# Three tiles of the recurrent projection at the start, diagonals in two fp32r parts, scans in another order, and the second slab of x in two halves

### What does this kernel compute?

```python
h = rmsnorm(x, norm_in_g)                       # x: 1024 tokens x 1024
z = einsum('bsd,de->bse', h, w_in)
q_lat, kv_lat, k_rope, g_mla, x_rnn, g_rnn = split(z)   # 256, 128, 32, 512, 512, 512
# attention half: latent queries and keys, rope, chunk-causal softmax over all 8 heads
y_mla = chunk_causal_attention(q_full, k_full, v)
# recurrent half
xr = causal_depthwise_conv(x_rnn, conv_w, conv_b)
r = sigmoid(xr @ w_a + b_a); i = sigmoid(xr @ w_x + b_x)     # 8 blocks of 64
log_a = -8 * r * softplus(-lru_param); a = exp(log_a)
u = sqrt(clip(1 - exp(2 * log_a), 1e-12)) * (i * xr)
h_t = a_t * h_{t-1} + u_t                        # associative scan over tokens
y = concat([rmsnorm(y_mla) * silu(g_mla), rmsnorm(y_rnn) * silu(g_rnn)])
return rmsnorm(x + y @ w_out, final_norm_g)
```

### Which lines change?

- Tile 2 of slabs 0 and 1 is projected in `x_early` beside tiles 0 and 1. The first weight pieces of these two slabs have 384 columns instead of 256 (192 KB instead of 128), and the rest of the weights comes in three transfers instead of two. Tile 2 takes banks 4 and 5, so all squares of slabs 1 to 7 share banks 6 and 7, and a square waits for the addition of the one before it.
- 1/rms is split into rstd_h and rstd_l (both VectorE). ScalarE makes the diagonals of the high part, VectorE those of the remainder, and TensorE spreads them in two fp32r products a half instead of one fp32 product.
- Slab 1 of x is transferred and rounded in two halves of 512 tokens, each with a semaphore of its own.
- On VectorE, scan 1 moves behind the first two row maxima; the halves of scan 3 follow the roundings T 2 and T 3 instead of row maximum 3 and rounding T 2. In group 2 of the attention the transposes T 9 come before the sum of the squared states.

```diff
@@ -64,9 +64,10 @@
         steps += [("R", 0) if last else ("S", 2 * g + 2)]
         if g >= 1:
             steps += [("PV", v - 1)]
+        steps += [("T", v + 1)]
         if g == 2:
             steps += [("SSR",)]
-        steps += [("T", v + 1), ("R", 1) if last else ("S", 2 * g + 3), ("PV", v)]
+        steps += [("R", 1) if last else ("S", 2 * g + 3), ("PV", v)]
         steps += [("T", v + 2)]
         steps += [("Y", g - 1)] if g >= 1 else []
         steps += [("PV", v + 1), ("T", v + 3)]
@@ -135,7 +136,7 @@
     RB = region(4)
     rstd_bc = at("rstd_bc", [P, SEQ], RB)
     rstd_x, minus_half = new("rstd_x", [P, NT]), new("minus_half", [P, NT])
-    rstd_x_sq = new("rstd_x_sq", [P, NT])
+    rstd_x_sq, rstd_h, rstd_l = new("rstd_x_sq", [P, NT]), new("rstd_h", [P, NT], F32R), new("rstd_l", [P, NT])
     ssq_q, r_q = new("ssq_q", [P, 1]), new("r_q", [P, 1])
     ssq_kv, r_kv, rstd2 = new("ssq_kv", [P, NT]), new("r_kv", [P, NT]), new("rstd2", [P, NT])
     sp, sp4, sp8 = new("sp", [P, 10, NC]), new("sp4", [P, NC]), new("sp8", [P, NC])
@@ -203,7 +204,7 @@
     XR = region(16)
     xr = [at(f"xr{c}", [P, SEQ], XR + 4 * KB * c) for c in range(NC)]
     squares = at("squares", [P, SEQ], XR + 12 * KB)
-    diag = at("diag", [P, NT, P], XR + 8 * KB)
+    diag_h, diag_l = (at(n, [P, NT, P], XR + off, F32R) for n, off in (("diag_h", 8 * KB), ("diag_l", 4 * KB)))
     fg_row, xres, ost = packed(XR, XR + 16 * KB, ("fg_row", [P, D], F32), ("xres", [P, D], F32), ("ost", [P, D], F32))
     HO = region(4)
     h_own = at("h_own", [P, KD, P], HO)
@@ -235,9 +236,10 @@
     par_in, const_in, rg_in, lat_in, ql_in, wq_in, res_in, out_done = map(sem, (
         "par_in", "const_in", "rg_in", "lat_in", "ql_in", "wq_in", "res_in", "out_done"))
     slab_in = [sem(f"slab_in{k}") for k in range(KD)]
+    second_half_in = sem("second_half_in")
     first_in = [slab_in[0], sem("second_piece_in"), sem("third_piece_in")]
     wx_in = [sem(f"wx_in{k}") for k in range(KD)]
-    wx_rest_in = [sem(f"wx_rest_in{i}") for i in range(2)]
+    wx_rest_in = [sem(f"wx_rest_in{i}") for i in range(3)]
     gate_in = [sem(f"gate_in{i}") for i in range(2)]
     wout_in = [sem(f"wout_in{i}") for i in range(2)]
     normed, scaled_dve, scaled_pool = map(sem, ("normed", "scaled_dve", "scaled_pool"))
@@ -251,6 +253,7 @@
     wl_hi, wl_lo, hown_ready = map(sem, ("wl_hi", "wl_lo", "hown_ready"))
     x_ready, tapped, conv_done, gate_ready, tanh_done, ix_done = map(sem, (
         "x_ready", "tapped", "conv_done", "gate_ready", "tanh_done", "ix_done"))
+    rstd_split, diag_hi = sem("rstd_split"), sem("diag_hi")
     inverted, half_scanned = sem("inverted"), sem("half_scanned")
     exp_done, min_done, sqrt_done, scan_done, hsq_done = map(sem, (
         "exp_done", "min_done", "sqrt_done", "scan_done", "hsq_done"))
@@ -276,7 +279,7 @@
         "r_ready", "r_added", "m_ready", "m_added", "sso_done", "gained", "rstdo_ready", "o_ready"))
 
     steps = attention_steps()
-    EARLY, LATE = slice(0, 2 * P), slice(2 * P, RNN)
+    AHEAD = 2
     POOL_SCALED = (2, 3)
     PIECES = (slice(0, HALF), slice(HALF, 3 * HALF // 2), slice(3 * HALF // 2, D))
     FIRST = (slice(0, HALF // 2), slice(HALF // 2, HALF), slice(HALF, SEQ))
@@ -286,6 +289,12 @@
     def passes(hi_a, lo_a, hi_b, lo_b):
         return ((hi_a, hi_b), (hi_a, lo_b), (lo_a, hi_b))
 
+    def first_cols(k):
+        return slice(0, 3 * P if k < AHEAD else 2 * P)
+
+    def other_cols(k):
+        return slice(first_cols(k).stop, RNN)
+
     def score_bank(n):
         return 6 if n % 2 == 0 else 0
 
@@ -305,16 +314,20 @@
             sync.dma_start(dst, src).then_inc(s, 16)
 
         for k in range(KD):
-            load(wx_raw[:, k, EARLY], a["w_x"][k][:, EARLY], wx_in[k])
+            load(wx_raw[:, k, first_cols(k)], a["w_x"][k][:, first_cols(k)], wx_in[k])
             if k == 0:
                 for c, s in zip(FIRST, first_in):
                     load(x_raw[:, k, c], a["xT"][k][:, c], s)
+            elif k == 1:
+                for half, s in enumerate((slab_in[k], second_half_in)):
+                    cols = slice(HALF * half, HALF * half + HALF)
+                    load(x_raw[:, k, cols], a["xT"][k][:, cols], s)
             else:
                 load(x_raw[:, k, :], a["xT"][k], slab_in[k])
-        for i in range(2):
-            ks = slice(4 * i, 4 * i + 4)
-            load(wx_raw[:, ks, LATE], a["w_x"][ks, :, LATE].rearrange("k p n -> p k n"), wx_rest_in[i])
-            if i == 0:
+        for i, ks in enumerate((slice(0, AHEAD), slice(AHEAD, 4), slice(4, KD))):
+            cols = other_cols(ks.start)
+            load(wx_raw[:, ks, cols], a["w_x"][ks, :, cols].rearrange("k p n -> p k n"), wx_rest_in[i])
+            if i == 1:
                 load(const[:, :], a["const"], const_in)
         load(wl_raw[:, :, LAT:], a["w_lat"].rearrange("k p n -> p k n"), lat_in)
         load(w_ql[:, :, :], a["w_ql"].rearrange("k p n -> p k n"), ql_in)
@@ -373,21 +386,25 @@
                     pe.wait_ge(wx_lo, 1)
                     for c in tiles:
                         x_pass(0, c, 2 * c, 2, (half,), False, False)
+            x_pass(0, 2, 4, 0, (0, 1), True, False)
+            x_pass(0, 2, 4, 2, (0, 1), False, False)
             for k in range(KD + 1):
+                tiles_of = (0, 1, 2) if k < AHEAD else (0, 1)
                 if 1 <= k < KD:
                     pe.wait_ge(wx_hi, k + 1)
-                    pe.wait_ge(h_hi, k + len(FIRST))
-                    for c in tiles:
-                        x_pass(k, c, 2 * c, 0, (0, 1), False, False)
+                    for halves in ((0,), (1,)) if k == 1 else ((0, 1),):
+                        pe.wait_ge(h_hi, k + len(FIRST) + (halves[-1] if k == 1 else 1))
+                        for c in tiles_of:
+                            x_pass(k, c, 2 * c, 0, halves, False, False)
                     pe.wait_ge(wx_lo, k + 1)
-                    for c in tiles:
+                    for c in tiles_of:
                         x_pass(k, c, 2 * c, 2, (0, 1), False, False)
                 if k == KD - 1:
                     sum_squares()
                 if k != 1:
                     behind = max(k - 1, 0)
                     pe.wait_ge(h_lo, behind + 2)
-                    for c in tiles:
+                    for c in (0, 1, 2) if behind < AHEAD else (0, 1):
                         mm = x_pass(behind, c, 2 * c, 1, (0, 1), False, k == KD)
                         if k == KD:
                             mm.then_inc(x_ready, 1)
@@ -401,8 +418,10 @@
 
         def spread_rstd():
             for half in range(2):
+                pe.wait_ge(diag_hi, half + 1)
+                pe.matmul(ps[:, 6 + half, :], ones_r[:, :], diag_h[:, 4 * half:4 * half + 4, :], start=True, stop=False)
                 pe.wait_ge(diag_ready, half + 1)
-                pe.matmul(ps[:, 6 + half, :], ones[:, :], diag[:, 4 * half:4 * half + 4, :], start=True, stop=True).then_inc(bc_ready, 1)
+                pe.matmul(ps[:, 6 + half, :], ones_r[:, :], diag_l[:, 4 * half:4 * half + 4, :], start=False, stop=True).then_inc(bc_ready, 1)
 
         def x_late(c, ks):
             if c == NC - 1:
@@ -628,9 +647,9 @@
 
         warm_up()
         x_early()
-        x_late(2, range(0, 1))
+        x_late(2, range(AHEAD, AHEAD + 1))
         spread_rstd()
-        x_late(2, range(1, KD))
+        x_late(2, range(AHEAD + 1, KD))
         rnn_gates(0)
         x_late(3, range(KD))
         query_latents()
@@ -679,7 +698,12 @@
     @block.scalar
     def _(act):
         def input_hi(k):
-            for c, s in zip(FIRST, first_in) if k == 0 else ((slice(0, SEQ), slab_in[k]),):
+            pieces = ((slice(0, SEQ), slab_in[k]),)
+            if k == 0:
+                pieces = zip(FIRST, first_in)
+            elif k == 1:
+                pieces = ((slice(0, HALF), slab_in[k]), (slice(HALF, SEQ), second_half_in))
+            for c, s in pieces:
                 act.wait_ge(s, 16)
                 act.activation(h_h[:, k, c], x_raw[:, k, c], ACT.Copy, scale=column("g_in", k)).then_inc(h_hi, 1)
                 if k == 0 and c.start == 0:
@@ -687,9 +711,17 @@
                     act.activation(sp[:, 2, :], sp[:, 1, :], ACT.Exp, scale=-1.0).then_inc(sp_exp, 1)
 
         def square_slab(k):
-            if k >= 3:
-                act.wait_ge(xsq_added, k - 2)
-            act.activation(squares[:, :] if k == 0 else pair(4 + 2 * (k % 2)), x_raw[:, k, :], ACT.Square).then_inc(xsq_done, 1)
+            if k >= 2:
+                act.wait_ge(xsq_added, k - 1)
+            act.activation(squares[:, :] if k == 0 else pair(6), x_raw[:, k, :], ACT.Square).then_inc(xsq_done, 1)
+
+        def high_diagonals():
+            act.wait_ge(const_in, 16)
+            act.wait_ge(rstd_split, 1)
+            for t in range(NT):
+                ins = act.activation(diag_h[:, t, :], ident, ACT.Copy, scale=f32(rstd_h[:, t:t + 1]))
+                if t % (NT // 2) == NT // 2 - 1:
```

(33 more changed lines are left out.)

### What did one profiled run look like?

The page is one execution under the profiler, slowest core; times in us unless marked ns, Lnnn a source line. Parts: engine busy times, 40 slices in busy tenths (PEclk is TensorE's granted clock), DMA queues, the critical chain, the costliest instruction groups (busy, mean ns, idle before and its releaser), DMA issues.

```text
span 165.1 us, 2342 instructions; the slowest of 8 cores (162.9 to 165.1 us)
## 1 busy us (share of the span) xinstructions
PE 152.3 (92%) x846; PEld 120.2 (73%) x846; DVE 111.8 (68%) x173; ACT 103.5 (63%) x161; POOL 78.5 (48%) x100
## 2 busy tenths in 40 slices
PE   7667999999999999999999999998979999999940
PEld 7455888866867886895898356656968979998840
DVE  1677999545996946661426389998996666645571
ACT  3477979404404924893795999946987939952031
POOL 1256544689400001604670898090529975791220
PEclk9999988999999999999999999999999999999996
DMA  4799999699920004400000001932958000000003
GB/s 96 185 338 328 308 327 288 188 252 332 370 105 0 0 0 155 165 4 0 0 2 0 4 0 53 303 153 60 268 193 240 6 0 4 2 0 0 2 0 127
DMA packets 10219, 20.04 MB, mean 121 GB/s; under 512 B 1760, under 2 KB 6112, under 8 KB 10208
## 3 DMA queue, kind: packets, MB, share of 16 engines
q1 hardware_dynamic: 10064, 19.87, 38.1%
q10 hardware_dynamic: 144, 0.03, 0.1%
HBM read 19.37 MB, written 0.52 MB: 121 GB/s over the span
## 4 chain that ended last, share of the span: by engine, by line
PE 59%; DVE 16%; ACT 10%; DMA 6%; issue 3%; POOL 3%; SPq 2%; POOLq 0%; ACTq 0%
PE ps L349 25%; PE ps L624 7%; PE ps L461 6%; DMA wx_raw<-w_x 6%; PE ps L572 5%; PE ps L431 3%; DVE mh L995 3%; PE ps L557 3%; ACT probs L766 3%; PE ps L545 2%; PE ps L440 2%; DVE nmax L1011 2%; SPq L305 2%; PE ps L477 2%; PE ps L405 1%
## 5 line engine op out<-in xcount | busy, mean ns | idle before, releaser
L349 PE MATMUL ps<-h_l,wx_h 128*128 128x512 f32 x64 | 18.9, 401 | 1.2 <-DVE h_l L931 1.2
L349 PE MATMUL ps<-h_h,wx_h 128*128 128x512 f32 x60 | 18.4, 407 | 0.9 <-POOL wx_h L1170 0.9
L349 PE MATMUL ps<-h_h,wx_l 128*128 128x512 f32 x64 | 19.1, 398 | 0.0
L1017 DVE TENSOR_TENSOR ptl<-ps,pth 128x256 fp32r<-128x256 f32 x32 | 12.0, 417 | 8.6 <-ACT pth L773 8.6
L461 PE MATMUL ps<-wl,h_h 128*128 128x320 f32 x64 | 17.8, 353 | 0.0
L349 PEld LDWEIGHTS ps<-h_l,wx_h 128*128 128x128 f32 x64 | 12.2, 194 | 4.1 <-DVE h_l L931 1.7
L349 PEld LDWEIGHTS ps<-h_h,wx_h 128*128 128x128 f32 x60 | 11.4, 193 | 4.8 <-POOL wx_h L1170 1.3
L496 PE MATMUL ps<-w_gate,h_own 128*128 128x512 f32 x32 | 14.5, 595 | 0.0
L349 PEld LDWEIGHTS ps<-h_h,wx_l 128*128 128x128 f32 x64 | 12.3, 193 | 2.6
L684 ACT ACTIVATE h_h<-x_raw,par 128x1024 fp32r<-128x1024 f32 (+2 forms) x10 | 9.8, 975 | 7.0 <-DMA x_raw<-xT 7.0
L461 PE MATMUL ps<-wl,h_l 128*128 128x160 f32 x64 | 14.1, 241 | 0.0
(11 more groups left out here) (206 smaller groups left out, 405.1 us busy)
## 6 DMA issues: line engine op xcount, KB each, us to landing
w_gate<-w_gate SPq DMA_DIRECT2D x2, 2048.0 KB, 13.3
w_out<-w_out SPq DMA_DIRECT2D x2, 2048.0 KB, 10.0
x_raw<-xT SPq DMA_DIRECT2D x7, 512.0 KB, 9.9
wx_raw<-w_x SPq DMA_DIRECT2D x8, 128.0 KB, 9.3
wx_raw<-w_x SPq DMA_DIRECT2D x2, 512.0 KB, 13.9
w_ql<-w_ql SPq DMA_DIRECT2D x1, 1024.0 KB, 13.4
wq<-w_q SPq DMA_DIRECT2D x1, 768.0 KB, 5.9
wl_raw<-w_lat SPq DMA_DIRECT2D x1, 640.0 KB, 15.9
```

Of the source, the lines that this page charges most:

```text
L349: mm = pe.matmul(ps[:, b + half, :], l[:, k, P * c:P * c + P], r[:, k, HALF * half:HALF * half + HALF], start=(first and n == 0), stop=last)
L1017: dve.tensor_tensor(ptl[v % 3][:, c], ps[:, 2 + v % 2, c], f32(pth[v % 3][:, c]), ALU.subtract).then_inc(pt_lo, 1)
```

### What were the times without the change?

| | before |
|---|---|
| median of 3 runs | 168.4 us (168.15 to 168.43) |
| the profiled execution, own time | 167.01 us |
| its span on the slowest core (7) | 165.1 us |
| spans of the 8 cores | 162.9 to 165.1 us |
| mean granted TensorE clock, core 7 | 0.981 |
| busy: TensorE / VectorE / ScalarE / GpSimd | 152.3 / 111.8 / 103.5 / 78.5 us |
| TensorE busy in 5:10, 10:15, 15:20 us | 3.53, 3.42, 5.00 us |
| VectorE busy in 40:60, 60:80, 100:120 us | 17.60, 9.42, 19.36 us |
| granted clock in 20:30 us, in 30:140 us | 0.83, 1.00 |
| chain that ended last | TensorE 59%, VectorE 16%, ScalarE 10%, DMA 6% |

### What was expected?

TensorE was taken to set the pace where the change acts, so time moves by what it stops waiting for: 0.7 us (head) + 1.2 us (attention) = 1.9 us off 168.4, giving 166.5 us, range 165.0 to 168.2.

### Did it help?

Change in run time: -0.62%.

| | before | after |
|---|---|---|
| median, same chip | 168.43 us (168.15 to 169.56, 5 runs) | 167.13 us (167.06 to 167.67, 5 runs) |
| ratio | | 0.9938, 95% interval 0.9914 to 0.9962 |
| the profiled execution, own time | 167.01 us | 167.09 us |
| its spans on the 8 cores | 162.9 to 165.1 us | 162.2 to 165.1 us |
| busy TensorE / VectorE / ScalarE / GpSimd, slowest core (7 before, 6 after) | 152.3 / 111.8 / 103.5 / 78.5 us | 154.2 / 112.4 / 106.3 / 78.3 us |

The change is 1.3 us faster. The profiled execution of before was a short one, 1.4 us under its median, so the two spans look alike; the traces must be compared stretch by stretch.

The account below looks back on a forecast made before the run.

Parts of the forecast that it names:

- both parts: Head and attention: 0.7 us gained in the head and 1.2 us in the attention.
- The attention: Scan 1 and a half scan: the new order removes TensorE waits of 0.58 and 0.90 us; 1.2 of 1.5 us counted.
- The head: Up to the first gates: over 2 us off TensorE's line, about 0.7 left; gates near 47.5 instead of 48.21 us.
- Its mechanism: Head: sum of squares later, serial chain follows; TensorE at the gates near 46 us waits for the convolution, near 47.3.
- How much of the early work falls into waits: Head, tile 2: 12 matmuls, near 3 us, fill 2.1 us of waits; the other 0.9 us delays the sum of squares.
- The chain of the diagonals: Behind the sum of squares: 0.35 us less, two fp32r passes replacing fp32 ones, despite the rstd split and ScalarE scaling.
- The other side named beforehand: Later sum and serial squares delay the convolution 2 us more, two scans stall the attention: 169.3 us; chance of slower 0.08.

### Why the prediction came near, and where its steps were wrong

**The main cause.** The kernel became 1.3 us faster (168.43 to 167.13 us) because the new order of VectorE's work in the attention took out all that TensorE waited for there (0.58, 0.90 and 0.36 us). With that order alone, and the old head, the kernel took 165.21 us against 167.08 (ratio 0.9844, interval 0.9786 to 0.9902). The new head alone made it slower, 167.85 us against 167.42 (1.0053, 1.0022 to 1.0084). The prediction was 166.5 us in a range of 165.0 to 168.2, with a gain of 1.9 us. Direction and range held, but it had both parts gaining, and one of them loses; that the total came near is luck.

**The attention was taken too small.** The forecast counted 1.2 us of 1.5, as VectorE is nearly full there. In every core the three stretches from the first gates to the end shrank by 0.73, 0.78 and 0.38 us, 1.89 in all. VectorE was as busy as before (19.3 of 20 us from 100 to 120 us), but its scans are not what TensorE waits for; put behind the row maxima and the roundings they left TensorE no wait at all. A full engine need not cost anything when its next result is the one that is waited for. The third part, 0.38 us, is TensorE's wait in front of the sum of squared states, for the last rounding of the attention's output (`ymT_l`); transposes now fill it. The diff moved them, and the forecast left this wait out of its sum.

**The head had the wrong sign: 0.7 us of gain were forecast, 1.8 us later start of the gates was measured on the mean core** (46.77 to 48.58 us). Its mechanism was the right one: the sum of squares moves later, a serial chain follows, TensorE arrives early and waits for the first convolution. That wait was 1.36 us after the change. Two terms were mis-sized.

1. *How much of the early work falls into waits.* The forecast took the 12 products of tile 2 as 3 us (at 0.227 us each they are 2.7), filled 2.1 us of waits with them and left 0.9 over. Both waits (1.23 us for h_l, 0.89 us for the third slab) were read off the slowest core of one execution. In the same trace no other core had the second one, and the first was between 0.29 and 1.31 us on the others. Behind the first h_l product TensorE had no wait on the other seven cores, so work put there costs its full length. It shows between that product and the end of the sum of squares: 20.14 us before and 21.93 after on cores at full clock, and 8 of the 12 new products at 0.227 us make 1.8. Core 0 in both kernels (timeline: start, length, idle before), first before, then after:

```profile
11.89 1.20 PE L349 MATMUL ps<-h_l,wx_h 128*128 128x512 f32 x4 [1.08 <-DVE h_l L931]
12.93 1.08 PE L349 MATMUL ps<-h_h,wx_h 128*128 128x512 f32 x4
13.85 1.08 PE L349 MATMUL ps<-h_h,wx_l 128*128 128x512 f32 x4
14.77 1.07 PE L349 MATMUL ps<-h_h,wx_h 128*128 128x512 f32 x4
```

```profile
11.84 1.66 PE L362 MATMUL ps<-h_l,wx_h 128*128 128x512 f32 x6 [1.22 <-DVE h_l L964]
13.34 1.52 PE L362 MATMUL ps<-h_h,wx_h 128*128 128x512 f32 x6
14.70 1.52 PE L362 MATMUL ps<-h_h,wx_l 128*128 128x512 f32 x6
16.05 1.07 PE L362 MATMUL ps<-h_h,wx_h 128*128 128x512 f32 x4
```

   On this core the h_l products start at the same time, the wait is still there although four more products stand in front of it, and slab 2 follows 4.2 us later instead of 2.9. On the mean of the cores they start 0.5 us later after the change (11.65 instead of 11.12 us), which makes 2.3 us in all. With only slab 0 projected early, four of its six products fall into the wait for h_l, and the stretch behind is 20.6 us on every core: slab 0 costs 0.46 us there, the second slab the other 1.33. That kernel took 164.93 us where the kernel before took 166.95.

2. *The chain of the diagonals.* Forecast 0.35 us shorter, measured 0.76 us longer (5.52 to 6.28 us from the sum of squares to the last spread). With fp32 diagonals put back in the kernel after it was 5.52 again. The saving of the fp32r products was counted as if TensorE set the pace, but it follows VectorE, whose diagonals take as long as before (2.31 us the two, 2.28 with fp32 ones). The split in front of them took 0.63 and 0.66 us where an operation of that size had taken 0.17, because GpSimd's subtractions run beside it: with GpSimd held back for them they took 0.17 us each and the stretch was 5.56 us. The page "SBUF — State Buffer" of the Trainium skill (Who interferes with whom) says that VectorE shares its second pair of ports with GpSimd: an instruction of VectorE with two inputs in SBUF contends with one of GpSimd that reads SBUF, and a `tensor_scalar` can too, in a mode in which whoever issues first has the pair for the whole instruction and the other is blocked. The traces agree: the small operations ended at 37.9 and 38.6 us, together with GpSimd's.

The time in front of the gates was slack before the change (1.38 us from the convolution to the gates) and took up part of this: 2.3 us for the sum of squares and 0.76 for the diagonals less 1.23 of slack is the 1.8 us. With 1.37 us of other products moved in front of the gates of the kernel after, all from the gates on was 1.36 us shorter, and on six of eight cores the gates followed the convolution as closely as before. So the slack that was spent is real time. On the other two cores the TensorE clock fell to half behind the new wait of 0.8 us for the diagonals, and the gates came 1.5 us later. That fall was seen on 10 of 48 cores with that wait and on none of 24 with fp32 diagonals; that the wait brings it is argued from these counts, not tested.

**Why the time shows less of the head's loss than the mean core does.** With the head alone the mean span of the cores grew by 1.56 us and that of the slowest core by 0.66. With the whole change, on the same chip, the mean span fell by only 0.23 us (163.56 to 163.33) and that of the slowest core by 1.06 (165.22 to 164.16). The slowest core of an execution is mostly one whose first slabs came late or whose granted clock dipped; where TensorE waits longer, more of the early work falls into waits. That last step is argued from core 7, where before the change both waits were present, and not tested. So the total came within 0.6 us by luck: the errors in the head and the one in the attention had opposite signs, and the slowest core showed less than half of the head's loss.

**The other side named beforehand** was a later sum of squares that delays the convolution by 2 us more, together with a stall of the attention by two scans ahead of the first rounding. The first half came true in size (the convolution of core 7 ended at 49.55, forecast near 47.3 us), though the squares, which were to be part of it, held nothing up. The second did not: no wait stood ahead of the first rounding's product.

### What carries over to other kernels?

Before work is moved into a wait, see on all cores whether the wait is there, and whether it is behind or ahead of the moved work in program order; what falls outside costs its full length wherever a serial chain hangs on the end of the stretch. Behind such a chain, price each engine's hand-over and not the products: a faster product behind a diagonal that is no faster saves nothing, and two small operations put in front of it cost 1.3 us instead of 0.34 because GpSimd worked beside them. A new wait of TensorE may cost more than its length: here its clock fell behind one on 10 of 48 cores. On a nearly full engine, put first what the pacing engine waits for and the results that nobody wants yet behind it; here that alone gave 1.9 us from the gates on.

### What was not expected of the hardware?

Two VectorE operations on 8 elements a partition took 0.63 and 0.66 us beside GpSimd's subtractions and 0.17 us without them. The first had one tensor input, the second two.

TensorE's granted clock fell to half behind short waits. Behind the wait of 0.8 us for the new diagonals it did so on 10 of 48 cores (1.5 us of TensorE's time where it was measured, 0.50 granted from 41 to 43 us), and in one kernel behind a wait of 1.85 us in front of the gates, whose 16 products then took 3.62 us instead of 1.95.

Cores 6 and 7 showed a granted clock between the full one and half of it in the head, in both kernels of the first pair: 0.81 from about 21 to 30 us before and from about 18 to 32 us after (windows of core 7 after: us, busy us with instruction counts of the engines, granted clock, DMA share, GB/s).

```profile
15.00:20.00 5.00, 5.00 (x22) 4.17 (x21) 5.00 (x5) 4.32 (x5) 2.97 (x5) 0.91 0.99 302
20.00:30.00 10.00, 10.00 (x39) 8.31 (x39) 9.59 (x8) 8.23 (x14) 5.68 (x8) 0.81 0.99 305
30.00:40.00 10.00, 9.18 (x46) 7.33 (x45) 2.82 (x5) 3.27 (x8) 4.69 (x6) 0.95 0.98 262
```

A product took 0.262 us there instead of 0.227 (by starts of four, 1.05 and 0.91 us apart), and after the change the sum of squares of cores 6 and 7 came 2.0 us later behind the first h_l product than on the others (24.0 and 23.9 against 21.93 us). The Trainium skill's page "TensorE: Matmul & The Clock Gate", Part 1, tells of a limit at 13/16 of the clock, which is 0.81, and puts it on a whole die. The level agrees; here only two of the die's four cores showed it, and cores 4 and 5 had 1.00 from 15 us on. Whether the longer stretch after the change comes from TensorE's fuller head stays open: in the profiled executions on other chips no core showed this level, with either head.
